# A two-layer decoder trunk: the first mixer rewritten as one pipeline over tiles of 128 tokens

### What is the reference?

```python
def diff_attention(h, w_qkv, q_gain, k_gain, lq1, lk1, lq2, lk2, subln_gain, w_o, rel_bias, lambda_init):
    qkv = h @ w_qkv                                  # (1024, 1024) @ (1024, 3072)
    q, k, v = jnp.split(qkv, 3, axis=-1)
    q = rms_norm(q.reshape(B, S, N_HEADS, 2, HEAD_DIM), q_gain) * (HEAD_DIM ** -0.5)
    k = rms_norm(k.reshape(B, S, N_HEADS, 2, HEAD_DIM), k_gain)
    v = v.reshape(B, S, N_HEADS, 2 * HEAD_DIM)       # 8 heads, HEAD_DIM 64
    lam = exp(sum(lq1 * lk1)) - exp(sum(lq2 * lk2)) + lambda_init
    logits = jnp.einsum('bqhcd,bkhcd->bhcqk', qi, k) + bias    # per block of 128 queries
    logits = jnp.where(dist >= 0, logits, -jnp.inf)            # causal
    p = jax.nn.softmax(logits, axis=-1)
    a = p[:, :, 0] - lam * p[:, :, 1]
    o = jnp.einsum('bhqk,bkhe->bqhe', a, v)
    o = rms_norm(o, subln_gain) * (1.0 - lambda_init)
    return o.reshape(B, S, ATTN_WIDTH) @ w_o

# layer: x += mixer(rms_norm(x)); x += hier_moe(rms_norm(x))
# hier_moe: the best of 4 groups, then the best 2 of its 8 experts, for each token:
#     (silu(xe @ w_gate[e]) * (xe @ w_up[e])) @ w_down[e], weighted and summed
```

### Which lines change?

The three weight-bearing stages of the first mixer and the attention become one unrolled loop of 72 steps. Step n is head n mod 8 of query tile n div 8, and steps -8 to -1 come ahead of tile 0. Into each step goes at most one long product of 8 matmuls of 128x512: in the first six steps of a tile the six projection blocks of the next tile, in the last two the output product of the tile before. The weights are loaded again for each tile, in 2 MB blocks through a ring of three buffers; only the last output product uses those already there. The turned results of all kinds share two PSUM banks and the long products two more, each handed on by a pair of semaphores. GpSimd's copies are gone. The reciprocal square root is taken as exp(-ln/2) on ScalarE, so that the mixer needs one table of functions; the tables are loaded by hand, the one for silu ahead of the expert loop. The small parameters and the routing table are moved by ScalarE's queue. In layer 0 the weights of experts 1 and 2 are requested when the last attention step is through TensorE, and those of expert 0 after the last output product.

```diff
--- before.py
+++ after.py
@@ -27,12 +27,66 @@
...
+STEPS = NT * HEADS
+FILL = 8
+V0, V1, K0, K1, Q0, Q1 = range(6)
+QKV_BLOCK = (4, 5, 2, 3, 0, 1)
+QK_TURN = {3: K0, 4: K1, 5: Q0, 7: Q1}
+
+
+def long_product(n):
+
+    i, h = divmod(n, FILL)
+    if i <= NT - 2 and h < 6:
+        return ("qkv", i + 1, h)
+    if 1 <= i and h >= 6:
+        return ("out", i - 1, h - 6)
+    return ("out", NT - 1, h) if i == NT else None
+
+
...
+def number_turns():
+
+    order = [("x", 0, 0), ("x", 0, 1)]
+    for n in range(-FILL, STEPS):
+        i, h = divmod(n, FILL)
+        if n >= 2:
+            order.append(("av", n - 2))
+        if n >= 1:
+            order.append(("p", n - 1, 0))
+        if i <= NT - 2 and h in QK_TURN:
+            order.append(("qk", i + 1, QK_TURN[h]))
+        if n >= 1 and (n - 1) // FILL >= 4:
+            order.append(("p", n - 1, 1))
+        if h == 2 and i >= 2:
+            order += [("ffn", i - 2, 0), ("ffn", i - 2, 1)]
+        if h == 3 and i >= 2:
+            order.append(("logit", i - 2))
+        if h == 4 and i >= 1:
+            order += [("o", i - 1, 0), ("o", i - 1, 1)]
+        if h == 6 and i <= NT - 3:
+            order += [("x", i + 2, 0), ("x", i + 2, 1)]
+    order += [("av", 62), ("p", 63, 0), ("p", 63, 1), ("av", 63)]
+    order += [("ffn", 6, 0), ("ffn", 6, 1), ("logit", 6), ("o", 7, 0), ("o", 7, 1)]
+    order += [("ffn", 7, 0), ("ffn", 7, 1), ("logit", 7)]
+    return {key: k for k, key in enumerate(order)}
...
+        w_ring = [view(R1 + 4096 * b, KD, BANK) for b in range(RING)]
+        E0 = R1 + 12288 * RING
+        S1, S2 = R1 + 12288, R1 + 12288 * 2
+        kT = view(S1, HEADS, S)
+        prob0 = [view(S1 + 8192 + 1024 * b, S) for b in range(2)]
+        prob1 = view(S1 + 10240, S)
+        probT = view(S1 + 11264, NT, P)
...
+        v = view(S2, NT, D)
...
+            for unit, k in F_NO.items():
+                kind, i, part = unit
+                if kind == "out" and i == NT - 1:
+                    continue
+                if k >= RING:
+                    sp.wait_ge(f_full[(k - RING) % 2], (k - RING) // 2 + 1)
+                block_ = QKV_BLOCK[part] if kind == "qkv" else part
+                src = wq if kind == "qkv" else wo
+                sp.dma_start(w_ring[k % RING], src[:, :, BANK * block_:BANK * (block_ + 1)]
+                             ).then_inc(w_full[k % RING], 16)
+                if k in (2, 3, 4):
+                    load_x(k - 1)
...
+                if l == 0:
+                    turn_done(sp, ("av", STEPS - 1))
+                    for e in (1, 2):
+                        for k in range(3):
+                            load_weights(e, e, k)
+                    product_done(sp, ("out", NT - 1, 0))
+                    product_done(sp, ("out", NT - 1, 1))
+                    for k in range(3):
+                        load_weights(0, 0, k)
+                else:
+                    after_phase(sp, "pool")
+                    for e, k in ((0, 0), (0, 1), (0, 2), (1, 0), (1, 1)):
+                        load_weights(e, e, k)
+                    sp.wait_ge(m.rows_in, 16)
+                    load_weights(1, 1, 2)
+                    load_weights(2, 2, 0)
+                    sp.wait_ge(w_in_sem[2][1], 16 * (first[1] + 1))
+                    load_weights(2, 2, 1)
+                    sp.wait_ge(w_in_sem[0][2], 16 * (first[2] + 1))
+                    load_weights(2, 2, 2)
...
-            nc.scalar.activation(x_std[:, i:i + 1], x_ssq[:, i:i + 1], ACT.Sqrt, bias=eps_t, scale=1.0 / D
-                                 ).then_inc(norm_std, 1)
+            nc.scalar.activation(x_ln[:, i:i + 1], x_ssq[:, i:i + 1], ACT.Ln, bias=eps_t, scale=1.0 / D
+                                 ).then_inc(norm_ln, 1)
+            act.wait_ge(norm_ln, n + 1)
+            nc.scalar.activation(x_rstd[:, i:i + 1], x_ln[:, i:i + 1], ACT.Exp, scale=-0.5).then_inc(norm_std, 1)
...
+            def turn_into(key, src, n):
+
+                k = T_NO[key]
+                if k >= 2:
+                    pe.wait_ge(t_free[k % 2], k // 2)
+                for j in range(n):
+                    last = nc.tensor.transpose(turn_bank(key)[:, P * j:P * (j + 1)], src(j), ident)
+                last.then_inc(t_full[k % 2], 1)
...
+            def att_scores(n):
+                i, h = divmod(n, HEADS)
+                if h % 4 == 0:
+                    turn_taken(pe, ("qk", i, K0 + h // 4))
+                    turn_taken(pe, ("qk", i, Q0 + h // 4))
+                width = P * (i + 1)
+                for c in range(2):
+                    if n >= 1:
+                        pe.wait_ge(exped[c], n)
+                    for w0 in range(0, width, BANK):
+                        w = min(BANK, width - w0)
+                        last = nc.tensor.matmul(psum[:, 2 * BANK * c + w0:2 * BANK * c + w0 + w],
+                                                qT[HD * c:HD * (c + 1), h, :],
+                                                kT[HD * c:HD * (c + 1), h, w0:w0 + w], start=True, stop=True)
+                    last.then_inc(scores[c], 1)
...
+            def product(unit):
+                kind, i, part = unit
+                k = F_NO[unit]
+                loaded = k if not (kind == "out" and i == NT - 1) else F_NO[("out", NT - 2, part)]
+                if k >= 2:
+                    pe.wait_ge(f_free[k % 2], k // 2)
+                pe.wait_ge(w_full[loaded % RING], 16 * (loaded // RING + 1))
+                if part == 0:
+                    for half in range(2):
+                        turn_taken(pe, ("x" if kind == "qkv" else "o", i, half))
+                src = tile_hT if kind == "qkv" else tile_T
+                for c in range(KD):
+                    last = nc.tensor.matmul(product_bank(unit), src[:, c, :], w_ring[loaded % RING][:, c, :],
+                                            start=c == 0, stop=c == KD - 1)
+                last.then_inc(f_full[k % 2], 1)
...
+            for n in range(-FILL, STEPS):
+                i, h = divmod(n, FILL)
+                if n == -3:
+                    pe.wait_ge(strip_in, 16)
+                    pe.wait_ge(line_sb, 1)
+                    for b in range(4):
+                        last = nc.tensor.matmul(bank(b), const[:, C_FLIP:], strip_flipped[:, 2 * b:2 * b + 2, :],
+                                                start=True, stop=True)
+                    last.then_inc(strip_turned, 1)
+                if n >= 0:
+                    if n == 0:
+                        pe.wait_ge(strip_kept, 1)
+                    att_scores(n)
+                if n >= 2:
+                    att_av(n - 2)
+                if long_product(n):
+                    product(long_product(n))
+                if n >= 1:
+                    att_turn(n - 1, 0)
+                if i <= NT - 2 and h in QK_TURN:
+                    qk_turn(i + 1, QK_TURN[h])
+                if n >= 1 and (n - 1) // FILL >= 4:
+                    att_turn(n - 1, 1)
+                if h == 2 and i >= 2:
+                    ffn_turn(i - 2)
+                if h == 3 and i >= 2:
+                    router_logits(i - 2)
+                if h == 4 and i >= 1:
+                    o_turn(i - 1, tile_normed)
+                if h == 6 and i <= NT - 3:
+                    x_turn(i + 2)
+            att_av(62)
+            att_turn(63, 0)
+            att_turn(63, 1)
+            att_av(63)
+            ffn_turn(6)
+            router_logits(6)
+            o_turn(7, o_rows[0].rearrange("p a b -> p (a b)"))
+            product(("out", 7, 0))
+            product(("out", 7, 1))
+            ffn_turn(7)
+            router_logits(7)
+            end_phase(pe, "mixer")
...
+            for n in range(-FILL, STEPS):
+                i, h = divmod(n, FILL)
+                before = long_product(n - 1) if n > -FILL else None
+                if before and before[0] == "qkv" and before[2] >= K0:
+                    qk_rstd(4 * before[1] + before[2] - K0)
+                if n >= 3:
+                    o_ssq(n - 3)
+                if h == 2 and i >= 1:
+                    o_rstd(i - 1)
+                if n >= 0:
+                    att_exp(n, 0)
+                    att_exp(n, 1)
+                if long_product(n):
+                    take_product(long_product(n))
+                if n >= 1:
+                    att_keep(n - 1, 0)
+                    if (n - 1) // FILL >= 4:
+                        att_keep(n - 1, 1)
+                if h == 0 and i >= 2:
+                    ffn_norm(i - 2)
+                if h == 1 and i >= 2:
+                    ffn_store(i - 2)
+                if i == -1 and h < 6:
+                    x_norm(h + 2)
...
+            att_keep(63, 0)
+            att_keep(63, 1)
+            o_ssq(61)
+            ffn_norm(6)
+            o_ssq(62)
+            ffn_store(6)
+            o_ssq(63)
+            o_rstd(7)
+            ffn_norm(7)
+            ffn_store(7)
+            end_phase(act, "mixer")
...
```

(198 more changed lines are left out.)

673 lines of the change are left out of this document (268 added, 405 removed).

### What did one profiled run look like?

The page is one execution under the profiler, slowest core; times in us unless marked ns, Lnnn a source line. Parts: engine busy times, 40 slices in busy tenths (PEclk is TensorE's granted clock), DMA queues, the critical chain, the costliest instruction groups (busy, mean ns, idle before and its releaser), DMA issues. The chain is left out here.

```text
span 2581.6 us, 33956 instructions
## 1 busy us (share of the span) xinstructions
PE 2266.2 (88%) x12006; PEld 1330.3 (52%) x12007; DVE 684.8 (27%) x1346; ACT 539.0 (21%) x1051; POOL 341.3 (13%) x659
## 2 busy tenths in 40 slices
PE   6999998889879929899989996799964999999992
PEld 3444445555545516466656664444543666666651
DVE  3222104767654330001000101533341101010103
ACT  3111103444431102122212221201001222222220
POOL 0000000000000032122222221000003222222220
PEclk9999997777879959899999998899977999999996
DMA  4000101000000059997899631600036878999996
GB/s 140 33 33 32 49 0 65 1 1 0 0 3 33 33 203 421 422 418 292 372 415 420 272 131 63 245 0 11 33 133 258 335 314 358 386 380 376 406 416 249
DMA packets 86109, 500.24 MB, mean 194 GB/s; under 512 B 25884, under 2 KB 28452, under 8 KB 51248
## 3 DMA queue, kind: packets, MB, share of 16 engines
q1 hardware_dynamic: 68720, 465.75, 44.5%
q0 software_dynamic: 17344, 33.88, 3.5%
HBM read 479.09 MB, written 40.14 MB: 201 GB/s over the span
## 5 line engine op out<-in xcount | busy, mean ns | idle before, releaser
L733 PE MATMUL psum<-arena 128*64 128x256 f32 x6272 | 712.9, 385 | 22.2 <-DMA arena<-in_w_up 19.9
L733 PEld LDWEIGHTS psum<-arena 128*64 128x64 f32 x6272 | 537.2, 139 | 221.4 <-issue 86.3
L548 PE MATMUL psum<-const,arena 128*128 128x128 f32 x1332 | 232.0, 310 | 174.7 <-DMA arena<-normed,gather_now 77.2
L761 PE MATMUL psum<-arena 128*64 128x512 f32 x1568 | 358.1, 597 | 25.8 <-ACT arena L909 25.8
L1236 DVE TENSOR_TENSOR arena<-arena,psum 128x128 f32<-128x128 f32 x196 | 47.5, 284 | 1070.3 <-PE psum L733 1070.3
L548 PEld LDWEIGHTS psum<-const,arena 128*128 128x128 f32 x1332 | 170.9, 153 | 267.3 <-issue 187.8
L583 PE MATMUL psum<-arena 128*128 128x512 f32 x512 | 230.8, 606 | 1.2 <-DVEq L295 1.2
L681 PE MATMUL psum<-arena 128*128 128x512 f32 x512 | 223.7, 595 | 0.7 <-ACT arena L928 0.7
L761 PEld LDWEIGHTS psum<-arena 128*64 128x64 f32 x1568 | 123.5, 136 | 192.8 <-issue 192.8
L622 PE MATMUL psum<-arena 64*128 64x512 f32 (+3 forms) x384 | 166.6, 669 | 11.4 <-ACT arena L856 10.3
L583 PEld LDWEIGHTS psum<-arena 128*128 128x128 f32 x512 | 97.7, 195 | 115.5 <-issue 115.5
(11 more groups left out here) (134 smaller groups left out, 1354.5 us busy)
## 6 DMA issues: line engine op xcount, KB each, us to landing
arena<-in_w_gate SPq DMA_DIRECT2D x64, 2048.0 KB, 10.4
arena<-in_w_up SPq DMA_DIRECT2D x64, 2048.0 KB, 10.9
arena<-in_w_down SPq DMA_DIRECT2D x64, 2048.0 KB, 10.8
arena<-expert_out SPq DMA_DIRECT2D x16, 1024.0 KB, 9.8
arena<-in_w_qkv SPq DMA_DIRECT2D x6, 2048.0 KB, 7.8
normed<-arena SPq DMA_DIRECT2D x16, 512.0 KB, 2.6
arena<-in_x SPq DMA_DIRECT2D x4, 1024.0 KB, 8.9
arena<-in_w_o SPq DMA_DIRECT2D x1, 4096.0 KB, 12.9
```

The lines of the kernel that those rows point to most:

```text
L548: last = nc.tensor.transpose(psum[:, BANK * dst_bank + P * k:BANK * dst_bank + P * (k + 1)], src(k), ident)
L733: last = nc.tensor.matmul(psum[T * h:T * (h + 1), BANK * at:BANK * at + HF], xT[:, k % 4, T * (k // 4):T * (k // 4 + 1)], w[:, k, HF * h:H ...
L761: last = nc.tensor.matmul(psum[T * h:T * (h + 1), BANK * DOWN:BANK * (DOWN + 1)], hiddenT[:, c, T * n:T * (n + 1)], wd[:, 2 * n + c, BANK ...
```

### How fast was the old version?

| what | value |
|---|---|
| measured time, median of 3 | 2583.48 us |
| time of the profiled execution | 2583.48 us, span 2581.6 us |
| mean granted TensorE clock | 0.917 |
| TensorE matmul busy | 2266.2 us (88%) |
| VectorE busy | 684.8 us (27%) |
| ScalarE busy | 539.0 us (21%) |
| GpSimd busy | 341.3 us (13%) |
| moved by DMA | 500.24 MB, mean 194 GB/s |
| ScalarE table loads in the expert loops | 98, 125.7 us |

### What was expected?

The prediction took TensorE as the first mixer's limit almost throughout. From 2583 us it took off 57 for the mixer, 5 for the front and 17 for experts loaded ahead, giving 2504 us, with an 80% range of 2455 to 2550 us.

### Faster or slower?

New time over old: 0.9513, so faster.

The new kernel takes 2456.42 us, the median of 4 runs (2448.49 to 2459.3), against 2583.18 us for the kernel before (median of 4, 2571.06 to 2586.35). The ratio is 0.9513, with a 95% interval of 0.9475 to 0.955: it is faster by about 127 us, and by 48 us more than the 2504 us forecast. The time lies inside the forecast range of 2455 to 2550 us, but only 1.4 us above its lower end.

What follows compares the result with a forecast made beforehand.

Steps and rivals of the forecast that it cites:

- Waits filled and clock kept: In the first mixer's attention, long products in nearly every step of tiles 0 to 6 keep TensorE working, clock near 1.
- The front: Before the first mixer's attention: projections no longer wait for the norms of all eight tiles, an estimated gain of 5 us.
- the attention's work at full clock: Attention stage, 400 to 770 us: 318 busy us at clock 0.77 are worth 245 us, 125 us less than 370.
- The experts ahead: Expert weights loaded early save most of a 15.3 us wait and the clock's dip at 1030 to 1100 us: 17 us.
- What was given back: Losses in the first mixer: last tile 28 us, drain 20 us, in-order waits 20 us, leaving a net gain of about 57.
- The last tile: End of the first mixer's attention: no projection left to mix in, so 82 us in place of 54, 28 us more.
- The drain behind it: After the last tile's attention: turn, product, norm and router in series, an estimated cost of 20 us.
- The in-order waits: In the first mixer: waits from one common pipeline run in order, an estimated cost of 20 us.
- The weights in time: First mixer: weights fetched again per tile arrive in time, a 2 MB block taking about 5 us at 423 GB/s.
- The routing's chain: Routing between the first mixer and the experts: the chain itself stays as it was, with no gain counted.
- The way to the slower side: Attention steps become serial engine rounds, 2 us new wait in each of 64, clock near 0.77: 2620 us; slower chance 0.05.

### Why the forecast had the right sign and too small a gain

**The main cause.** The gain is 127 us, of which 117.6 us lie ahead of the routing, and it comes from long products (8 matmuls of 128x512, 7 us together) standing between the attention steps. With the same work, tile order and transfers, but the attention and the long products of a tile in separate blocks, the kernel took 2577.89 us, as much as before, and the mixer ended at 923.6 us against 803.3 us. The long products act in two ways. They fill TensorE's waits for the softmax and keep its clock up. And each attention step computes scores for two components of 64 rows each, which can run side by side in the two halves of the array's rows if the PSUM banks that both are written to are free: with a long product between the steps they are, before they often were not. With both components made to use the same 64 rows, so that nothing runs side by side, the mixer ended at 863.8 us, 60.5 us later.

The kernel before had a part of this overlap. Its score time, each step's time multiplied by the clock granted in it (1 is full clock), comes to 125 us; the new kernel's to 79 us, and without any overlap it is 140 us. So an estimate of the parts is 46 us (125 - 79) for the side by side run and, for the waits and the clock, the other 72 us of the 117.6 us.

**Waits filled and clock kept: right.** The forecast was that the attention's waits would vanish behind the long products and the granted clock stay near 1. It is 0.98 from 33 to 668 us, with TensorE 97% busy, where the attention had 86% at 0.77. The front and the mixer together were to gain 62 us. Without any side by side run the mixer ended 57.1 us earlier than before (863.8 against 920.9), and with as much of it as before it would be the 72 us above.

**The step that failed: the attention's work at full clock.** The forecast took TensorE's 318 busy us at clock 0.77 as 245 us of fixed work, and so assumed that the score products cost the same in any surroundings. They do not. TensorE was busy with scores for 166.6 us before and for 88.6 us in the new kernel, and the clock accounts for a part only: at full clock, a step of 1024 columns took 3.78 us before and 1.99 us after, and steps of 896 columns took up to 3.43 us before and 1.78 us after. The Trainium skill, "TensorEngine Tiling (Array Packing)", section Key Properties, says that tiles of the array operate independently and can execute their matmuls in parallel; the 1.78 us against 3.27 us for the same eight records, with only the rows changed, agree. The missing term is the 46 us of the estimate; the forecast was short by 48 us in all.

**Luck.** The measured time is inside the range by 1.4 us only. The experts ahead and the front were put too high, by 11 and 5 us, and this offset a part of what was missing in the mixer.

**Why before had only a part of it.** The two components read different halves of the rows already. But in many steps the exponential freed the bank of component 1 only when component 0 of the next step had begun: where it ran from 515.77 to 516.67 us, the scores that began at 515.14 us took 3.43 us, and where it ended at 474.76 us, those that began at 474.67 us took 2.00 us. Waiting for both banks gave the overlap in the kernel before, without any long product, and made it slower, 2663.77 us, since TensorE's waits for the exponentials grew from 10.3 to 76.3 us and for the combined probabilities from 25.4 to 65.1 us.

**What was given back: about right.** The last tile, without projections to mix in, was put at 82 us for its attention; from 668 to 740 us, 72 us, TensorE was 75% busy at 0.83. The drain behind it was put at 20 us. From 760 to 795 us it is a chain of short products, norms and two long products; the two took 16.4 us, and the other 19 us are the drain. The in-order waits, also put at 20 us, were about 20 us from 33 to 668 us, 8.6 us of them for copies of the turned probabilities.

**The weights in time: right.** With the mixer's weights loaded only once the mixer ended at 800.4 us, so 113 MB of further traffic cost 2.9 us, little more than the 1.5 us by which two kernels with the same mixer differ. A 2 MB block was put at 5 us; it landed 8.1 us (median) after its request, which the ring of three buffers covered: no product waited for it.

**The front, 5 us: wrong.** The first projection product starts at 32.69 us, against 32.45 us. TensorE's wait is now for the first tile's norm (24.4 us) and the small parameters (4.9 us), whatever the number of tiles.

**Experts ahead, 17 us: too large.** They are worth about 6 us: with the old requests the kernel took 2462.76 us, and its experts of layer 0 took 626.6 us against 620.6 us. TensorE's wait for expert weights from 800 to 1600 us fell from 15.3 to 12.6 us only. The transfers run at 420 GB/s again from 875 us on; the likely reason, not tested, is that the ring of three slots has no room for more during the routing. The routing's chain of 43 us stayed, as foreseen, and so did layer 1.

**The way to the slower side**, a serial round of the engines in each step, did not come. In the last tile, where no long product stands in the step, TensorE waited 15.3 us for VectorE in six steps, about 2.6 us each; a long product of 7 us covers that.

### What carries over to other kernels?

Put long independent products between the steps of a chain in which the engines wait for each other, and measure the gain against a version with the same blocks apart: here that was 120 us in the mixer. A product that uses half of the rows may have a partner for the other half; whether the two overlap depends on both being ready together, so read the length of several such groups at a stated clock before taking their busy time as fixed work. One group is not enough: the same eight records took 2.00 us in one step of the kernel before and 3.43 us in another. Where both were made ready by waiting, with nothing to do meanwhile, the kernel became 3.4% slower.

### What was not expected of the hardware?

Two score components of 896 columns in float32, on different halves of the rows and in different PSUM banks, took 1.78 us together at full clock, 3.27 us on the same half, and 1.77 us each when the product with v, of 128 rows, stood between them. That last order ended the mixer 42 us later than the same-half one (905.6 against 863.8 us), over 64 steps. The Trainium skill, "TensorEngine Tiling (Array Packing)", section Key Properties, says that a change of tiling mode drains TensorE. The direction agrees with the 42 us, but no run here separates the drain from the later start of component 1.
